# RMSNorm sums taken by tokens with 128 moving columns at two places, and one norm's spread moved between two modulation blocks

**Profiler page.** The page is one execution under the profiler, slowest core; times in us unless marked ns, Lnnn a source line. Parts: engine busy times, 40 slices in busy tenths (PEclk is TensorE's granted clock), DMA queues, the critical chain, the costliest instruction groups (busy, mean ns, idle before and its releaser), DMA issues.

```text
span 1268.1 us, 18950 instructions
## 1 busy us (share of the span) xinstructions
PE 1235.7 (97%) x8160; PEld 934.2 (74%) x8160; DVE 592.4 (47%) x960; ACT 485.0 (38%) x742; POOL 81.1 (6%) x87
## 2 busy tenths in 40 slices
PE   8999989999999999999999999999999999999997
PEld 7887888999998989989999999634434344343432
DVE  3677766454556587485665666522122121212111
ACT  4534465434445644565664454411111111111102
POOL 4021000000000221011121000000000000000000
PEclk9999999999998999999999999999999999999999
DMA  9787445655543634354356559999999999999995
GB/s 352 273 281 251 165 133 197 235 182 185 182 135 133 210 131 166 136 188 161 133 178 219 168 167 386 378 412 420 421 421 421 420 421 421 421 421 421 420 420 234
DMA packets 103414, 349.45 MB, mean 276 GB/s; under 512 B 6339, under 2 KB 9841, under 8 KB 79265
## 3 DMA queue, kind: packets, MB, share of 16 engines
q1 hardware_dynamic: 101488, 345.56, 71.2%
q0 software_dynamic: 1664, 2.60, 0.8%
q10 hardware_dynamic: 176, 0.07, 0.0%
HBM read 347.15 MB, written 1.05 MB: 275 GB/s over the span
## 4 chain that ended last, share of the span: by engine, by line
PE 82%; DMA 6%; DVE 5%; ACT 3%; SPq 2%; issue 1%; DVEq 0%; ACTq 0%
PE bank L551 45%; PE bank L977 14%; PE bank L1017 7%; DMA weights<-in_expert_w_gate 4%; PE bank L763 2%; DMA weights<-in_expert_w_up 2%; PE bank L475 2%; PE bank L578 2%; SPq L2374 1%; PE bank L510 1%; DVE WHL L1474 1%; ACT WHL L1037 1%; PE bank L818 1%; SPq L2372 1%; PE bank L820 1%
## 5 line engine op out<-in xcount | busy, mean ns | idle before, releaser
L551 PE MATMUL bank<-XH,WHL 128*128 128x256 f32 x2912 | 535.6, 285 | 4.1 <-DVE XL L1494 2.7
L551 PEld LDWEIGHTS bank<-XH,WHL 128*128 128x128 f32 x2912 | 458.0, 192 | 8.9 <-issue 6.2
L551 PE MATMUL bank<-XL,WHL 128*128 128x256 f32 x1456 | 412.3, 283 | 0.0
L1474 DVE TENSOR_TENSOR WHL<-weights,WHL 128x1024 fp32r<-128x1024 f32 x222 | 278.2, 1273 | 202.6 <-ACT WHL L1037 202.0
L1037 ACT ACTIVATE WHL<-weights 128x1024 fp32r<-128x1024 f32 x222 | 229.7, 1054 | 190.7 <-PE bank L551 175.6
L551 PEld LDWEIGHTS bank<-XL,WHL 128*128 128x128 f32 x1456 | 280.2, 192 | 0.1
L977 PE MATMUL bank<-arena 128*64 128x512 f32 x476 | 140.9, 595 | 2.1 <-DMA arena<-in_expert_w_gate 2.1
L551 PE MATMUL bank<-WHL,XH 128*128 128x512 f32 x320 | 101.0, 392 | 0.0
L977 PEld LDWEIGHTS bank<-arena 128*64 128x64 f32 x476 | 42.8, 137 | 69.8 <-issue 63.2
L2193 DVE SCALAR_TENSOR_TENSOR y_lo<-bank,small,y_hi 128x512 fp32r<-128x512 f32 x30 | 22.4, 751 | 120.2 <-ACT y_hi L1448 119.5
L1017 PE MATMUL bank<-arena,masks 128*64 128x512 f32 x264 | 75.7, 596 | 0.7 <-ACT masks L1435 0.7
(11 more groups left out here) (369 smaller groups left out, 1352.4 us busy)
## 6 DMA issues: line engine op xcount, KB each, us to landing
weights<-in_w_in SPq DMA_DIRECT2D x58, 1024.0 KB, 4.9
arena<-in_expert_w_gate SPq DMA_DIRECT2D x31, 1024.0 KB, 26.0
arena<-in_expert_w_down SPq DMA_DIRECT2D x31, 1024.0 KB, 26.3
arena<-in_expert_w_up SPq DMA_DIRECT2D x28, 1024.0 KB, 25.4
weights<-in_w_ada SPq DMA_DIRECT2D x22, 1024.0 KB, 8.3
weights<-in_expert_w_down SPq DMA_DIRECT2D x16, 1024.0 KB, 26.3
weights<-in_expert_w_gate SPq DMA_DIRECT2D x15, 1024.0 KB, 26.2
weights<-in_expert_w_up SPq DMA_DIRECT2D x14, 1024.0 KB, 26.1
```

What stands on the lines that cost most here:

```text
L551: ins = e.matmul(o, l, r, start=first, skip_group_check=True, stop=g.part == g.parts - 1 and k == g.kc - 1 and n == 2)
L1474: e.tensor_tensor(lo, unit_weights(g, u), hi, ALU.subtract).then_inc(S.w_lo, 1)
```

**Timings so far.**

| | before |
|---|---|
| time, median of 3 runs | 1270.12 us (1269.85 to 1270.98) |
| the profiled execution's own time | 1269.79 us |
| its span | 1268.1 us |
| PE busy | 1235.7 us (97%) |
| PEld, DVE, ACT busy | 934.2, 592.4, 485.0 us |
| chain that ended last, by engine | PE 82%, DMA 6%, DVE 5%, ACT 3% |
| DMA over the span | 276 GB/s in the mean, 420 GB/s in the last third |

**Task.**

```python
def rmsnorm(x, w):
    x32 = x.astype(jnp.float32)
    y = x32 * lax.rsqrt(jnp.mean(x32 * x32, axis=-1, keepdims=True) + EPS)
    return (y * w.astype(jnp.float32)).astype(x.dtype)
...
    h = h + g1 * mix
    u = rmsnorm(h, norm2_w[l]) * (1.0 + sc2) + sh2
    ff = (jax.nn.silu(u @ w_ffn_gate[l]) * (u @ w_ffn_up[l])) @ w_ffn_down[l]
    h = h + g2 * ff
return rmsnorm(h, final_norm_w)
...
# second block
mix = _hybrid_mixer(_rmsnorm(h, norm_mix_w[l]), ...)
```

**Change tried.** At both places the squares become the stationary operand and 128 columns move: ones at the first, the two weight columns repeated 64 times at the second. The first place's root and reciprocal then act on two columns (`token_rstd`) in place of 256, and a new `norm_spread`, put between the two modulation blocks, transposes the result over the partitions into PSUM, from where the scaling reads it. The dummy matmuls there are dropped. In `norm_apply` the low-half split of a chunk follows one scaling later in place of two.

```diff
             def norm_sums(i):
...
-                    ins = e.matmul(bank[4][:, 0:T], ones[:, :], scratch[:, k, :], start=k == 0, stop=k == KC - 1,
-                                   skip_group_check=True)
+                    for j in range(TT):
+                        ins = e.matmul(bank[4][:, j * P:(j + 1) * P], scratch[:, k, j * P:(j + 1) * P], ones[:, :],
+                                       start=k == 0 and j == 0, stop=k == KC - 1 and j == TT - 1, skip_group_check=True)
                 ins.then_inc(S.ss, 1)
                 free[4] = (S.rms, i + 1)
+
+            def norm_spread(i):
+                clear(5)
+                w.wait_ge(S.rstd, i + 1)
+                spread(bank[5][:, 0:T], token_rstd).then_inc(S.across, 1)
+                free[5] = (S.nrm, KC * (i + 2))
...
             def third_sums(ks):
...
-                        ins = e.matmul(bank[4][:, 2 * j:2 * j + 2], scratch[:, k, j * P:(j + 1) * P], wmix[:, 1:3, k],
+                        ins = e.matmul(bank[4][:, j * P:(j + 1) * P].rearrange("p (n s) -> p n s", s=2),
+                                       scratch[:, k, j * P:(j + 1) * P],
+                                       wmix[:, 1:3, k].unsqueeze(1).broadcast_to([P, P // 2, 2]),
...
             norm_sums(0)
             ada_sum(10)
+            norm_spread(0)
             ada_sum(11)
-            spin(5, 3)
...
# ScalarE, norm_rms
-                e.activation(rstd[:, :], bank[4][:, 0:T], ACT.Sqrt, bias=epsc[:, 0:1],
+                e.activation(token_rstd, bank[4][:, 0:T:P], ACT.Sqrt, bias=epsc[:, 0:1],
                              scale=1.0 / D).then_inc(S.rms, 1)
...
# VectorE
             def norm_rstd(i):
                 w.wait_ge(S.rms, i + 1)
-                e.reciprocal(rstd[:, :], rstd[:, :]).then_inc(S.rstd, 1)
+                e.reciprocal(token_rstd, token_rstd).then_inc(S.rstd, 1)
 
             def norm_apply(i, base, weight, shift):
-                w.wait_ge(S.rstd, i + 1)
+                w.wait_ge(S.across, i + 1)
                 w.wait_ge(S.scl, i + 3)
-                for k in range(KC + 2):
+                for k in range(KC + 1):
                     if k < KC:
                         e.scalar_tensor_tensor(out=scratch[:, k, :], in0=hT[:, k, :],
-                                               scalar=scl[:, weight + k:weight + k + 1], in1=rstd[:, :],
+                                               scalar=scl[:, weight + k:weight + k + 1], in1=bank[5][:, 0:T],
                                                op0=ALU.mult, op1=ALU.mult).then_inc(S.nrm, 1)
-                    if k >= 2:
-                        split_x(base + k - 2, k - 2, scratch[:, k - 2, :], modc[:, shift + k - 2:shift + k - 1])
+                    if k >= 1:
+                        split_x(base + k - 1, k - 1, scratch[:, k - 1, :], modc[:, shift + k - 1:shift + k])
...
-            e.tensor_copy(token_fin, bank[4][:, 1:2 * TT:2]).then_inc(S.rs2, 1)
+            e.tensor_copy(token_fin, bank[4][:, 1:T:P]).then_inc(S.rs2, 1)
             w.wait_ge(S.rs2, 1)
-            e.scalar_tensor_tensor(out=token_rstd, in0=token_fin, scalar=EPS, in1=bank[4][:, 0:2 * TT:2], op0=ALU.mult,
+            e.scalar_tensor_tensor(out=token_rstd, in0=token_fin, scalar=EPS, in1=bank[4][:, 0:T:P], op0=ALU.mult,
                                    op1=ALU.add).then_inc(S.rs2, 1)
```

More of the change, by code:

```diff
@@ L1342, in scalar @@
                 split_x(46 + k, k, scratch[:, k, :], (S.u2, k + 1))
-            w.wait_ge(S.across, 2)
+            w.wait_ge(S.across, 3)
             e.activation(r1[:, :], bank[4][:, 0:T], ACT.Copy).then_inc(S.r1, 1)
@@ L1968, in vector @@
             e.reciprocal(token_fin, token_fin).then_inc(S.fin_v, 1)
-            w.wait_ge(S.across, 1)
+            w.wait_ge(S.across, 2)
             for k in range(KC + 2):
```

**Outcome.** About level: a run takes 0.21% more time than it did.

The changed kernel took 1273.03 us (median of 10 runs, 1270.42 to 1274.08), the kernel before 1269.98 us (10 runs, 1269.52 to 1270.98). The ratio is 1.0021, 95% interval [1.0013, 1.0029]: slower by 0.2%, and its runs spread over 3.7 us where those of before spread over 1.5.

What follows compares the result with a forecast made beforehand. TensorE was taken to bound everything up to the experts. About 2.0 us gained at the second place less 0.2 lost at the first made 1.8 gained, hence 1268.3 us, range 1267.0 to 1270.0.

Steps and rivals of the forecast that it cites:

- first place: The feed-forward norm: GEMM starts about 0.4 us earlier, third weight unit lands perhaps 0.2 later; 0.2 us lost.
- second place: The sums ahead of the second block, up to the next GEMM: clock stays at 1.00, about 2.0 us gained.
- The step that failed: From both places to the kernel's end: TensorE bounds everything up to the experts, so the 1.8 us gain reaches the end.
- the sums: Ahead of the second block: 32 passes at about 0.12 us end near 405.4 us, 0.4 earlier.
- what lies between them and the GEMM: Behind the sums ahead of the second block: transposes and low-rank matmuls at full clock save about 0.9 us.
- the GEMM up to its second half: The GEMM after the sums ahead of the second block: its first 1.6 us, at half speed before, gain about 0.7.
- the extra split ahead of the last scaling: Feed-forward norm: one more subtraction there makes ScalarE reach the weights later, the third weight unit perhaps 0.2 us later.
- The way to end slower that was named: Idle gaps after the sums drop the clock, second place gains nothing, later weight unit costs about 0.6: 1270.7 us.

**Why the prediction was wrong.**

The forecast was 1268.3 us with a range of 1267.0 to 1270.0; the kernel took 1273.03, before it 1269.98.

**The main cause: TensorE, faster at the second place, waits behind the next GEMM for a load of 0.5 KB.** Behind that GEMM (`gq`) stand four matmuls on a small weight, `gk_up`. One semaphore counts the loads of `gk_up`, of the token positions and of `theta` (128 numbers, 0.5 KB), and TensorE waits for all of them, though it needs `gk_up` only. The sums with 128 moving columns bring TensorE 1.56 us earlier to the end of the low-rank matmuls amid that GEMM, which releases 1 MB weight loads. They are now issued at 416.14 us, ahead of the `theta` load at 416.70, which before was the first (417.01 against 417.70). It lands after 8.4 us and not 5.6, and TensorE idles 3.2 us and then runs until about 431 us at half clock. With `theta` and the positions on another semaphore the kernel took 1268.62 us: this wait and what follows from it cost 4.41 us, more than the whole loss. With the weight loads held back until `theta` had landed it took 1268.82. The kernel before with the same split of the semaphore took 1270.39, no faster than without it. With the second place changed alone it took 1272.91, so that the part that gains locally makes a loss as large as the whole.

**The step that failed** is that a gain made at the second place passes whole to the end: "TensorE bounds everything up to the experts and the freed buffers start their loads, so the gain should reach the end". The buffers did start their loads earlier, and that was the harm. In the kernel before `theta` had landed at 422.6 us and TensorE went on at 423.45: a margin of 0.85 us, less than the 2.0 forecast for the second place. The trace before the change has this margin and the order of the loads; the prediction has no term for either, and nothing waited there yet. By the margin alone TensorE would have waited some 0.25 us; the change in the order of the loads made it 3.2.

**The second place itself was right.** The forecast was a clock held at 1.00 and 2.0 us gained; the clock was 1.00 from the sums to the GEMM, and the stretch from the sums to the second half of the GEMM went from 15.88 to 14.17 us, 1.7 gained. By its terms: the sums gained 0.26 us (forecast 0.4), what lies between them and the GEMM 0.63 (0.9), the GEMM up to its second half 0.82 (0.7). The first of these held a slip: 32 passes at the prediction's own 0.12 us are 3.84 us, which end at 405.56 and not near 405.4; measured are 3.82.

**The first place was mis-sized.** The forecast was 0.2 us lost, as the scaling would start 0.2 earlier, the GEMM 0.4 earlier, and the third block of the GEMM's weights still be ready 0.2 later. Measured: 0.68 lost (14.06 to 14.74 us from the sums to that block, and 14.75 with this place changed alone). The scaling started no earlier (6.06 us behind the start of the sums, before 6.02) and the GEMM 0.07 earlier, for the modulation block and the two transposes took all that the short reciprocal gave: VectorE idled 1.76 us for them. That the extra split ahead of the last scaling delays ScalarE's weights was right. It takes 0.49 us, VectorE waits 0.18 more for ScalarE ahead of the first split, and there was nothing to set against the two.

**The way to end slower that was named**, the clock falling in the gaps behind the sums, did not happen there. The clock fell in the wait that was not foreseen. With dummy matmuls in that wait the clock stayed at 1.00 and the stretch from the first place's sums to VectorE's last operation was 2.1 us shorter; so of the 5.3 us that the changed kernel's profile loses there against the one without the wait, 3.2 are the wait and 2.1 the clock.

**What to carry to other kernels.**

When a change brings an engine earlier to a point, read how much margin every load has that it will meet there, the smallest too, and compare it with the gain; a wait that is not in the profile can be 0.85 us away. Ask which loads the faster engine releases, and whether they now go ahead of a small one that others wait for. Two ways out took the wait away here: a semaphore of its own for the small load, so that nobody waits for data that it does not read (1268.62 us), and holding the big loads back until the small one has landed (1268.82 us). To issue the small load earlier is a third, which no run tried. A norm's shorter reciprocal gains nothing if its result then stands behind another block in TensorE's program order.

**What the runs showed of the hardware.**

A 0.5 KB load that GpSimd issued took 3.3 to 5.6 us to land when issued 0.6 to 1.3 us ahead of a burst of 1 MB loads on another queue, 4.3 us when the burst was held back until it had landed, and 7.3 to 8.4 us when issued some 0.6 us behind the start of the burst.

TensorE kept the clock of 1.00 through an idle wait of 2.1 us in one execution, and fell to 0.50 within one of 3.2 us in another. Of the time that the half clock cost there, 2.7 us by a batch of matmuls 27 us later, 0.9 came back at a later wait that grew shorter. Matmuls with two moving columns, issued one after the other, did not hold the clock: it fell within the sums, and at different points. In a run of the kernel before with nothing but `theta` and the positions on another semaphore, the sums took 5.01 us where the first profile of the same sums has 4.08, and the stretches of that run read:

```profile
400.80:403.00 2.20, 2.19 (x20) 2.20 (x20) 1.46 (x4) 2.01 (x7) 0.00 (x0) 0.99 0.03 7
403.00:406.00 3.00, 2.82 (x14) 2.73 (x13) 0.15 (x1) 0.00 (x0) 0.00 (x0) 0.50 0.00 0
406.00:411.00 5.00, 3.91 (x15) 2.38 (x16) 3.93 (x14) 2.52 (x7) 0.00 (x0) 0.50 0.00 0
```

There the second place took 1.6 us more than in the first profile (17.44 us from the sums to the second half of the GEMM, against 15.88; a third profile with these sums has 15.94). So the 1.7 us gained at this place are what the first profile shows; against this run it would be 3.3. With 128 moving columns the clock stayed at 1.00 through this place in all five profiles that have them, and the stretch took 14.11 to 14.18 us.

The end of the program can differ by 3 us: the kernel with the dummy matmuls in the wait (26 more records) ended 2.6 us after the start of VectorE's last operation, the seven other profiles 5.6 to 6.0.
